# Twenty-four early gate tiles instead of sixteen, in a decoder block on eight cores

## The diff under test

The number of early gate tiles goes from 16 of four weights to 24 of six. The list of tiles by token block, the paces of their weights and the slots change. Of the eight more, four wait for their store in the buffers of the exponentials (`E`) and four in the second half of the second accumulator; two more semaphores tell when those stores are done, and the first exponentials and the first accumulation of the second head pair wait for them. The paces of the weights of steps 0 and 1 change, the model's link starts at 4.5 instead of 0, and the `LATE` and `SPARE` tables have other values.

```diff
-N_EARLY, IN_ACC = 16, 8
-EARLY_PACE = (1, 3, 6, 9)
-EARLY_SLOT = (6, 7, 1, 3)
-EARLY = (((0, 0), (1, 0), (2, 0)),
-         ((0, 1), (1, 1), (2, 1), (3, 0), (3, 1)),
-         ((0, 2), (1, 2), (2, 2), (3, 2)),
-         ((0, 3), (1, 3), (2, 3), (3, 3)))
+N_EARLY, IN_E, IN_ACC, IN_ACC_B = 24, 4, 8, 4
+EARLY_PACE = (0, 2, 6, 10, 10, 15)
+EARLY_SLOT = (6, 7, 1, 3, 5, NW)
+EARLY = (((2, 0), (1, 0)),
+         ((0, 1), (1, 1), (2, 1), (3, 1), (3, 0)),
+         ((4, 0), (2, 2), (3, 2), (0, 2), (4, 1), (4, 2)),
+         ((0, 3), (5, 3), (2, 3), (1, 2), (3, 3), (0, 0), (5, 0), (5, 1), (1, 3), (4, 3), (5, 2)))
...
-        self.op("ex", "A", 1.24, 0.1, (("sc", m + 1), ("pv", m + 1 - NE)), src=sc, gives=True, **where)
+        self.op("ex", "A", 1.24, 0.1, (("sc", m + 1), ("pv", m + 1 - NE), ("gs", IN_E if m < NE else 0)), src=sc, gives=True, **where)
...
-        elif hp == 0:
-            ready.append(("gs", IN_ACC))
+        else:
+            ready.append(("gs", IN_E + IN_ACC + (IN_ACC_B if hp else 0)))
...
-        link = 0.0
+        link = 4.5
...
-LATE = {"a1": 4.8, "ac": -1, "bg": 8.6, "bn": -7.3, "ev0": -2.8, "ev1": 1.1, "ex": -0.7, "ez": 11.8,
-        "fl": -12.5, "fw": 4.9, "gea": -12.7, "gev": 16.2, "gp": 3.9, "hT": -6.5, "mk": 5.3, "norm": 9.2,
-        "pv": -0.2, "qn": -1.3, "rs": 3.4, "sc": -1.1, "sp": 4.7, "sq": -3.6, "ss": -0.8, "tp": -4.5,
-        "v": 2.2, "vc": -1.6, "vg": 3.7, "yb": -4.9}
-SPARE = {"a1": 0, "bg": 1, "fo": 0, "gp": 1, "qk": 0, "sc": 1, "sp": 2, "tp": 2, "ug": 2, "v": 0}
+LATE = {"a1": 5, "ac": -1, "bg": 8.6, "bn": -7.3, "ev0": -2.8, "ev1": 6.5, "ex": -0.7, "ez": 12.4,
+        "fl": -12.7, "fw": 5.5, "gea": -11.4, "gev": 16.2, "gp": 0.9, "hT": -6.5, "mk": 5.1, "norm": 8.3,
+        "pv": -0.2, "qn": -1.3, "rs": -0.2, "sc": -1.1, "sp": -1.1, "sq": -3.6, "ss": -0.6, "tp": -4.3,
+        "v": 2.2, "vc": -1.6, "vg": 3.7, "yb": -7.9}
+SPARE = {"a1": 0, "bg": 1, "fo": 0, "gp": 0, "qk": 0, "sc": 1, "sp": 2, "tp": 2, "ug": 0, "v": 0}
...
-    o.weights_of(0, late=4, pace=(7, 12, 16))
+    o.weights_of(0, late=4, pace=(3, 14, 16))
...
-    o.weights_of(1, pace=(15, 19, 17))
+    o.weights_of(1, pace=(16, 19, 20))
...
-        in_halo = [m.at(f"early_h{k}", [128, 512], F32, base + 4096 * k)[0] for k in range(N_EARLY - IN_ACC)]
-        self.early = in_acc + in_halo
+        in_acc_b, _ = m.ring("early_b", IN_ACC_B, [128, 512], F32, a0 - 8192)
+        in_halo = [m.at(f"early_h{k}", [128, 512], F32, base + 4096 * k)[0] for k in range(8)]
...
+        in_e, _ = m.ring("early_e", IN_E, [128, 512], F32, off)
+        self.early = in_e + in_acc + in_acc_b + in_halo
...
             elif kind == "ex":
                 if i >= NE:
                     q.wait_ge(S["pv_mm"], i + 1 - NE)
+                else:
+                    self.early_gone(q, 0)
...
                 if one.halo and one.t0 < 8:
-                    q.wait_ge(self.g_early[1], 16 * (N_EARLY - IN_ACC))
+                    self.early_gone(q, 3)
...
                     if one.hp == 0:
-                        q.wait_ge(self.g_early[0], 16 * IN_ACC)
+                        self.early_gone(q, 1)
                     if one.hp == 1:
+                        self.early_gone(q, 2)
```

More of the change, by code:

```diff
@@ L635, in __init__ @@
         self.xf_in = [self.semaphore(f"xf_in{i}") for i in range(NOT)]
-        self.g_early = [self.semaphore(f"g_early{i}") for i in range(2)]
+        self.g_early = [self.semaphore(f"g_early{i}") for i in range(4)]
         self.g_out = [self.semaphore(f"g_out{i}") for i in range(NGS)]
@@ L748, in gate_place, with early_gone @@
         if k < N_EARLY:
-            return self.early[k], self.g_early[k // IN_ACC], 0
+            return self.early[k], self.g_early[sum(k >= n for n in (IN_E, IN_E + IN_ACC, IN_E + IN_ACC + IN_ACC_B))], 0
         r = k - N_EARLY
         return self.gs[r % NGS], self.g_out[r % NGS], 16 * (r // NGS)
+    def early_gone(self, q, n):
+        q.wait_ge(self.g_early[n], 16 * (IN_E, IN_ACC, IN_ACC_B, N_EARLY - IN_E - IN_ACC - IN_ACC_B)[n])
     def sync_program(self):
@@ L778, in sync_program @@
                     q.wait_ge(self.g_out[n], 16 * len(range(n, N_GATES - N_EARLY, NGS)))
-                for sent in self.g_early:
-                    q.wait_ge(sent, 16 * IN_ACC)
+                for n in range(4):
+                    self.early_gone(q, n)
                 q.wait_ge(S["vp_mm"], 32)
```

## The computation

```python
h = rmsnorm(x)                                  # x: 4 x 4096 x 1024
a_u, a_v, a_gate, qkv, b_gate, g_a, g_b = split(h @ w_in)      # 10240 columns
# branch A: spatial gating in chunks of 128 tokens
ya = gelu(a_u) * (tril(w_s) @ layernorm(gelu(a_v)) + b_s) * silu(a_gate)
ya = ya @ w_oa
# branch B: 8 heads of 64, three patterns (window, dilation) = (128,1), (512,4), (2048,16)
yb = sum over patterns of exp(q_n @ k_n) @ v, divided by the sum of all denominators
yb = (yb * silu(b_gate)) @ w_ob
out = x + (sigmoid(g_a) * ya + sigmoid(g_b) * yb) @ w_out
```

## Where the time went without the edit

| | before |
|---|---|
| median of 3 runs | 940.18 us (937.93 to 941.3) |
| profiled execution, its own time | 935.36 us |
| its span, slowest core on the page / all cores | 933.3 us / 931.2 to 934.0 us |
| TensorE (PE) busy | 908.8 us, 97% |
| VectorE (DVE) busy | 631.6 us, 68% |
| ScalarE (ACT) busy | 507.7 us, 54% |
| GpSimd (POOL) busy | 180.4 us, 19% |
| granted TensorE clock, by core | 0.999 to 1.000 |

### One profiled run, no edit

One profiled execution on the slowest core, in us unless ns is written; L12 is line 12 of the kernel. 1 busy time (PEld: TensorE's weight loads), 2 busy tenths in 40 slices (PEclk: granted clock), 3 DMA queues, 4 the chain that ended last, 5 costly groups with the idle time before them and its releaser, 6 DMA issues.

```text
span 933.3 us, 20643 instructions; the slowest of 8 cores (931.2 to 934.0 us)
## 1 busy us (share of the span) xinstructions
PE 908.8 (97%) x7264; PEld 521.7 (56%) x7264; DVE 631.6 (68%) x920; ACT 507.7 (54%) x879; POOL 180.4 (19%) x240
## 2 busy tenths in 40 slices
PE   1999999999999999999999999999999999999998
PEld 1555666566667676566756684454444444444443
DVE  3656788876666788976689887898778633233343
ACT  4668876666665767777587648743333322222100
POOL 5541201000000000000001000024444534333100
PEclk9999999999999999999999999999999999999999
DMA  8999432221201112110115420011221395532297
GB/s 247 275 266 233 91 93 58 47 50 32 46 24 35 24 24 32 28 25 13 24 20 77 77 53 6 1 47 24 46 40 24 84 209 103 114 84 68 93 303 258
DMA packets 34323, 79.33 MB, mean 85 GB/s; under 512 B 3888, under 2 KB 5040, under 8 KB 34224
## 3 DMA queue, kind: packets, MB, share of 16 engines
q0 software_dynamic: 15216, 26.61, 18.9%
q1 hardware_dynamic: 16560, 43.00, 14.1%
q10 hardware_dynamic: 2448, 8.40, 3.0%
HBM read 87.83 MB, written 16.78 MB: 112 GB/s over the span
## 4 chain that ended last, share of the span: by engine, by line
PE 93%; DVE 2%; DMA 2%; issue 2%; ACT 1%; SPq 0%; POOL 0%; DVEq 0%; ACTq 0%; POOLq 0%
PE pb L914 22%; PE pb L1021 15%; PE pb L932 14%; PE pb L1007 12%; PE pb L968 9%; PE pb L1029 6%; PE pb L959 5%; PE pb L944 3%; PE pb L920 3%; PE pb L988 2%; DMA xt<-xo 2%; PE pb L905 1%; DVE sta L1251 1%; DVE sT L1268 0%; DVE vn L1263 0%
## 5 line engine op out<-in xcount | busy, mean ns | idle before, releaser
L914 PE MATMUL pb<-hTo,wr 128*128 128x512 bf16 x768 | 181.1, 379 | 0.0
L1072 ACT ACTIVATE E<-pb 128x512 bf16<-128x512 f32 x192 | 102.7, 595 | 28.6 <-PE pb L944 28.5
L914 PEld LDWEIGHTS pb<-hTo,wr 128*128 128x128 bf16 x768 | 71.5, 98 | 78.4 <-issue 0.4
L1007 PE MATMUL pb<-hTo,wr 128*128 128x512 bf16 x512 | 111.3, 379 | 1.3 <-DVE sT L1268 1.3
L826 POOL DMA_DIRECT2D wr<-w_in x68 | 37.7, 555 | 386.4 <-PE pb L914 238.5
L932 PE MATMUL pb<-wr,hTo 128*128 128x128 bf16 x1536 | 107.4, 221 | 0.0
L1064 ACT ACTIVATE lr<-pb,cf 128x512 f32<-128x512 f32 (+1 forms) x120 | 81.2, 677 | 35.7 <-PE pb L920 34.5
L932 PEld LDWEIGHTS pb<-wr,hTo 128*128 128x128 bf16 x1536 | 97.4, 120 | 4.1
L1057 ACT ACTIVATE sq<-pb 128x512 bf16<-128x512 f32 (+1 forms) x120 | 70.2, 585 | 53.6 <-PE pb L914 53.0
L1007 PEld LDWEIGHTS pb<-hTo,wr 128*128 128x128 bf16 x512 | 49.9, 98 | 60.7 <-issue 1.5
L1182 DVE TENSOR_TENSOR E<-E,cbf 128x512 bf16<-128x512 bf16 x192 | 71.5, 422 | 17.8 <-ACT E L1072 17.1
(11 more groups left out here) (89 smaller groups left out, 1355.6 us busy)
## 6 DMA issues: line engine op xcount, KB each, us to landing
wr<-w_in POOLq DMA_DIRECT2D x68, 256.0 KB, 4.8
xt<-xo SPq DMA_DIRECT2D x16, 512.0 KB, 10.0
xt<-xh SPq DMA_DIRECT2D x16, 512.0 KB, 7.0
gl<-gates SPq DMA_DIRECT2D x32, 256.0 KB, 3.5
xf<-xo ACTq DMA_DIRECT2D x16, 512.0 KB, 6.0
out<-ot SPq DMA_DIRECT2D x16, 512.0 KB, 5.1
gates<-gs SPq DMA_DIRECT2D x16, 256.0 KB, 2.2
gates<-early SPq DMA_DIRECT2D x8, 256.0 KB, 7.0
```

Source lines behind the costliest of these rows:

```text
L914: ins = tn.matmul(ps[:, 0:one.n], w[:, kc, :], src[:, kc, one.t0:one.t0 + one.n], start=(kc == 0), stop=(kc == 7))
L1007: ins = tn.matmul(ps[:], w[:, kc, :], self.hTo[:, kc, one.g * 512:(one.g + 1) * 512], start=(kc == 0), stop=(kc == 7))
L1072: sc.activation(self.E[i % NE][:, h].rearrange("p b c q -> p (b c q)"), self.bank[one.src.banks[h][1]][:], AF.Exp, scale=8.0).then_inc(S[" ...
```

## A guess before measuring

The prediction took TensorE, busy for 908.8 of 933.3 us, to bound the kernel. About 2 us back at the start, with the added traffic covered, gave 940.2 - 2 = 938 us, with a range of 931 to 945 us.

## On the chip

The kernel needs nearly the same time, 0.31% less.

Over 20 executions the kernel after took 936.68 us (median), the kernel before 940.42 us over its own 20. The ratio is 0.9969, with a 95% interval of 0.996 to 0.9978: faster by 0.3%. Executions in which the cores of one die ran at a clearly lower clock (one of the 20 of before) are left out of the ratios and of the means of cores in this document. The profiled execution of after took 937.62 us, its slowest core 935.6 us. The profiled execution of before, 935.36 us, is faster than that one, and faster than each of the 20 timed executions of before, of which the fastest took 937.93 us. That of after is the second slowest of its 20. So the two profiles compare a good execution of before with a poor one of after.

A forecast was written before the change was run, and what follows sets the result against it.

The forecast's parts named there:

- the 2 us: Before the first projection: about 2 us expected back of 4.75 us of partly overlapping GpSimd and VectorE waits.
- a stretch that the forecast held to be full: From 20 us on, where TensorE is dense, a stretch of 20 us was said to leave it idle for 0.26 us.
- its two likeliest cases: Outcomes for the whole kernel: faster by over 0.3%, chance 0.40, and within 0.3%, chance 0.36.
- the transfer model starts its link later, which reorders these queues: At the start: a later link start in the model was to reorder the queues of the early loads and copies.
- Moving eight tiles forward fills no hole; a time saved must come from an earlier start: Whole kernel: eight gate tiles moved forward remove no TensorE work and alone fill no hole; only an earlier start saves time.
- About 2 us back at the start: Before the first projection at 24.64 us: moved loads shorten GpSimd's 2.29 us and VectorE's 2.46 us waits by about 2 us.
- the other side: Near 30 us: late first gate weights leave TensorE out of tiles, idle for 5 us, 945 us; slower by over 0.3%: 0.24.
- the gate weights that the forecast named: The first gate weights, following the query weight and six chunks, were to land near 30 us and leave TensorE idle.
- 10 us of added traffic: Where DMA is full: eight stores and two weights, 2.6 MB at 253 GB/s, covered by eight tiles' 13.8 us of work.

## Review

### Why the prediction was right in its number and wrong in its reasons

The forecast was 938 us, between 931 and 945 us, faster by over 0.3% as the likeliest case. It came to 936.68 us, faster by 0.3%. The path to it was not the one forecast, so that the number fits is luck: the 2 us were to come at the start, which got worse, and the gain came from a stretch that the forecast held to be full. The ratio, 0.9969 (0.996 to 0.9978), also lies on the edge between its two likeliest cases.

**The main cause.** In the kernel before, halo chunks of x (tokens of the half before the core's own) can land late between 40 and 120 us; in a second profiled execution, of 941.69 us, ScalarE waited for some on all eight cores. ScalarE, which works in order, stands at such a chunk's sum of squares; the squares of a finished projection are queued behind it, and TensorE waits for those. On that execution's slowest core TensorE was idle for 5.3 us in that stretch, 4.0 us of it behind halo chunks and 1.1 us behind an own chunk, and eight matmuls after the longest gap took 1.4 us more at a granted clock of 0.56. Which core it strikes changes (six different cores were the slowest in nine executions), and the slowest of eight sets the time. With halo loads of half the size and every instruction in its place the kernel took 936.53 us, ratio 0.9969: without those late loads the kernel gains as much as by the whole change (the link carries less then, too). In the kernel after, in one execution each, ScalarE still waits 2.6 us for halo chunks, as a mean of the cores, against 5.2 us, but TensorE only 0.25 us for squares, against 2.5 us. A mean granted clock of 0.998 or less, which the three cores with the longest gaps of that execution of before show, stood on 88 of 456 cores in 57 executions of before, on one of 160 of after.

**The tiles in the title are not what gained.** The new tables, link and paces with the old sixteen tiles took 936.52 us, ratio 0.997; the twenty-four tiles and the new paces with the old tables 939.42 us, ratio 0.9999. The new paces of the first two steps' weights alone, with sixteen tiles, took 937.38 us, ratio 0.9971: they put the first halo load behind five gate stores instead of seven in SyncE's queue, and on one core the seventh left at 64.94 instead of 71.51 us. The forecast's "the transfer model starts its link later, which reorders these queues" failed: the start of 4.5 moves no operation on any engine, neither put into the kernel before nor taken out of the kernel after. The parts don't add up, since one stall can be taken away only once. With the old tables and the new paces, twenty-four tiles instead of sixteen leave the same 0.7 us of idle TensorE between 40 and 120 us, but start 2.0 us later (20.9 and 18.9 us idle up to 40 us), and the kernel takes 2.0 us longer (ratios 0.9999 and 0.9971, from two sets of runs). Which entries of the new tables make up for that was not tried.

**"Moving eight tiles forward fills no hole; a time saved must come from an earlier start"** failed in its second half. It rested on a trace in which TensorE was idle for 0.26 us between 60 and 80 us (and even these stand on a core with missing matmul records). That execution took 935.36 us, below all three times known then (937.93 to 941.3 us): the holes of the ordinary executions weren't in it; in the execution of 941.69 us TensorE was idle for 2.9 us between 40 and 120 us, as a mean of six cores, against 0.3 us. The 4.8 us between the trace's time and the median should have been read as a term without a row.

**"About 2 us back at the start"** failed in sign. GpSimd and VectorE did let go: the wait at the weight load fell from 2.29 to 0.51 us, and the fourth chunk was copied 3.1 us earlier. But the first projection then waited 3.5 us (3.1 to 4.5 us by core) for the query's weight, and began 0.75 us earlier on core 0. A second wait of 1.4 us followed at 29.95 us. Idle TensorE up to 40 us rose from 18.6 and 19.3 us, in two executions of before, to 20.8 us. That comes near what the forecast named for the other side, TensorE out of tiles near 30 us for 5 us, but is 1.5 to 2.2 us, and TensorE waited for the query's weight and a normalised chunk, on no core for the gate weights that the forecast named.

**A wait that was left out.** Every core of before stood 1.3 to 1.5 us near 620 us, where TensorE waited for VectorE's copy to the buffer `sT`; it is gone in both kernels with the new tables of the late phase, and stands in every kernel with the old ones (1.0 to 1.3 us, as means of cores). The waits of the first trace listed it, and the sum didn't have it.

**The terms as they came**, from the second profiled execution of before (941.69 us) and that of after (937.62 us): start +1.5 us, 40 to 120 us -2.5 us, `sT` -1.3 us, together -2.3 us as a mean of cores. Over all compared executions the mean of the cores fell by 1.2 us only (935.0 to 933.8 us), since that execution of before is a slow one, and the slowest core by 2.5 us (937.8 to 935.3 us): about half of the gain is that the slowest core stands nearer to the mean. That the eight tiles, 13.8 us of work, cover 10 us of added traffic was right as far as it went: TensorE was full between 40 and 100 us on core 0, and idle for 0.4 us as a mean of six cores.

**Open.** Beside the sixteen tiles with the new tables, the twenty-four start 2.3 us later (20.8 and 18.5 us idle) and yet take the same time: their mean of the cores is higher (933.8 and 932.6 us), but their slowest core stands 1.4 us above it and not 2.9 us. With the sixteen, 10 of 48 cores show a mean granted clock of 0.998 or less; in their one trace it is core 2, and the low stretch lies at the start: a gap of 2.34 us before 32.65 us, and 3.5 us at a granted clock of 0.59 behind it. The gap there is 0.8 to 2.4 us on the eight cores of that trace, and 0.9 to 1.7 us with the twenty-four, where the full rate follows on all. So the eight tiles, or the other paces of the gate weights that come with them, seem to pay for their later start with a steadier one; no run isolates it.

### What to carry to other kernels

Set the profiled execution's own time beside the median before reading its waits: a trace 4.8 us faster than the median doesn't hold the waits that make the median. On an engine that works in order, an operation that waits for a transfer holds everything behind it, so such an operation belongs behind the work that another engine is waiting for, its load has to be issued earlier, or the other engine needs work of its own meanwhile. With eight cores the slowest sets the time, so a stall that strikes now one core and now another costs more than its mean. When a change moves a list and its tuning tables together, run each with the other's old half before giving the credit to the one in the title.

### What the runs showed of the hardware

A transfer of 512 KB had a median of 10.0 us from issue to landing for own chunks and of 7.0 us for halo chunks on the page of before. On the slowest core of its second profiled execution the six halo loads issued between 60 and 92 us, where the core's DMA moved 237 GB/s, had a median of 15.8 us, and one took 18.75 us. The cores of one execution differ by up to 7.4 us (933.2 to 940.6 us) while doing the same work.

A gap of 3.16 us on TensorE was followed by 3.7 us at a granted clock of 0.56, and with sixteen tiles and the new tables one of 2.34 us by 3.5 us at 0.59. Gaps of 0.87 and 1.06 us on the core of the first were followed by matmuls at the full rate (eight in 1.89 us), and so was one of 2.38 us on another core of the second kernel: the length of the last gap alone doesn't decide it.
